# Two passes over k in a weight product: high halves first, then low halves

**Trace summary.** How to read it: one execution, slowest core, us unless ns; L and a number is a source line. 1 busy time by engine, 2 the same in 40 slices (tenths; PEclk the granted TensorE clock), 3 DMA queues, 4 the chain that set the end, 5 groups by cost and what they waited for, 6 DMA issues and landing times.

```text
span 2847.7 us, 32326 instructions
## 1 busy us (share of the span) xinstructions
PE 2726.4 (96%) x13194; PEld 2212.5 (78%) x13194; DVE 1396.3 (49%) x2121; ACT 1041.1 (37%) x1623; POOL 210.9 (7%) x187
## 2 busy tenths in 40 slices
PE   4999899999999999999998999999999989999998
PEld 3887788888776667888887888878877768888887
DVE  7687477773455554555435333244334344533322
ACT  3576432222456564332323223232234432322321
POOL 1000100000104341000110000000001000100000
PEclk9999999999999999999999999999999979999999
DMA  7433155564210001223332232322222112223231
GB/s 265 145 119 104 60 171 190 171 200 133 100 52 16 23 8 59 95 91 102 96 98 68 95 102 92 95 82 96 97 75 89 67 37 97 83 95 100 91 102 56
DMA packets 78548, 278.88 MB, mean 98 GB/s; under 512 B 8560, under 2 KB 10928, under 8 KB 78144
## 3 DMA queue, kind: packets, MB, share of 16 engines
q1 hardware_dynamic: 78400, 276.82, 29.7%
HBM read 274.69 MB, written 2.10 MB: 97 GB/s over the span
## 4 chain that ended last, share of the span: by engine, by line
PE 90%; DVE 5%; ACT 3%; issue 1%; DMA 1%; DVEq 0%; SPq 0%; ACTq 0%
PE bank L497 25%; PE bank L499 25%; PE bank L498 25%; PE bank L882 2%; PE bank L560 1%; PE bank L561 1%; PE bank L562 1%; DVE h_lo_f L1638 1%; PE bank L863 1%; PE bank L845 1%; DVE ada_acc L1571 1%; DVE w_lo L1548 1%; PE bank L453 1%; PE bank L889 1%; PE bank L687 1%
## 5 line engine op out<-in xcount | busy, mean ns | idle before, releaser
L497 PE MATMUL bank<-h_hi,w_hi 128*128 128x512 f32 (+1 forms) x2256 | 877.1, 389 | 23.6 <-DVE h_lo L1648 16.8
L498 PE MATMUL bank<-h_lo,w_hi 128*128 128x512 f32 (+1 forms) x2256 | 867.6, 385 | 0.0
L499 PE MATMUL bank<-h_hi,w_lo 128*128 128x512 f32 (+1 forms) x2256 | 867.3, 384 | 0.0
L1548 DVE TENSOR_TENSOR w_lo<-raw,w_hi 128x1024 fp32r<-128x1024 f32 (+2 forms) x430 | 526.4, 1238 | 519.3 <-ACT w_hi L1028 519.0
L1028 ACT ACTIVATE w_hi<-raw 128x1024 fp32r<-128x1024 f32 (+2 forms) x430 | 435.0, 1032 | 407.8 <-PE bank L499 352.2
L497 PEld LDWEIGHTS bank<-h_hi,w_hi 128*128 128x128 f32 x2256 | 428.2, 190 | 111.7 <-DVE h_lo L1648 20.9
L499 PEld LDWEIGHTS bank<-h_hi,w_lo 128*128 128x128 f32 x2256 | 428.0, 190 | 84.0
L498 PEld LDWEIGHTS bank<-h_lo,w_hi 128*128 128x128 f32 x2256 | 428.4, 190 | 82.2 <-issue 0.2
L497 PE MATMUL bank<-mid_hi,w_hi 128*128 128x512 f32 (+1 forms) x792 | 294.1, 371 | 0.0
L498 PE MATMUL bank<-mid_lo,w_hi 128*128 128x512 f32 (+1 forms) x792 | 293.1, 370 | 0.0
L499 PE MATMUL bank<-mid_hi,w_lo 128*128 128x512 f32 (+1 forms) x792 | 293.0, 370 | 0.0
(11 more groups left out here) (313 smaller groups left out, 3026.1 us busy)
## 6 DMA issues: line engine op xcount, KB each, us to landing
raw<-in_ada SPq DMA_DIRECT2D x96, 512.0 KB, 4.6
raw<-in_up SPq DMA_DIRECT2D x88, 512.0 KB, 3.6
raw<-in_bup SPq DMA_DIRECT2D x88, 512.0 KB, 3.5
raw<-in_down SPq DMA_DIRECT2D x32, 512.0 KB, 3.8
raw<-in_bdown SPq DMA_DIRECT2D x32, 512.0 KB, 3.6
raw<-in_b_conv SPq DMA_DIRECT2D x24, 512.0 KB, 3.4
raw<-in_down SPq DMA_DIRECT2D x16, 384.0 KB, 3.1
raw<-in_bdown SPq DMA_DIRECT2D x16, 384.0 KB, 3.1
```

The source lines that it names most:

```text
L497: e.matmul(out[:, tokens], hi[:, ws], x_hi, start=first and i == 0, stop=False)
L498: e.matmul(out[:, tokens], hi[:, ws], x_lo, start=False, stop=False)
L499: m = e.matmul(out[:, tokens], lo[:, ws], x_hi, start=False, stop=last and i == nk - 1)
L1548: e.tensor_tensor(w_lo[q % SPLIT_SLOTS][:, 0:n], raw[slot][:, 0:n], hi.bitcast(F32), ALU.subtract).then_inc(weights_lo.up(q), 1)
```

**Old kernel.**

| what | value |
|---|---|
| time, median of 3 runs | 2849.55 us (2847.29 to 2850.58) |
| profiled execution, its own time | 2849.42 us |
| span of the profiled execution | 2847.7 us |
| mean granted TensorE clock | 0.979 |
| PE busy | 2726.4 us (96%), 13194 matmuls |
| PEld (weight loads) busy | 2212.5 us (78%) |
| DVE busy | 1396.3 us (49%) |
| ACT busy | 1041.1 us (37%) |
| chain that ended last | PE 90%, DVE 5%, ACT 3% |

**Task.**

```python
def conv_ffn(h, w_up, conv_w, conv_b, w_down):
    a, v = jnp.split(h @ w_up, 2, axis=-1)
    ...
    return (jax.nn.silu(a) * v) @ w_down

def swiglu(x, w_gu, w_down):
    g, u = jnp.split(x @ w_gu, 2, axis=-1)
    return (jax.nn.silu(g) * u) @ w_down

# layer 0: rmsnorm, hgrn2 mixer, conv_ffn; layer 1: rmsnorm, nsa mixer, conv_ffn
# second block: rmsnorm, swiglu; rmsnorm, hybrid mixer (conv + gated linear attention); rmsnorm, swiglu
# each mixer: (h @ w_in) -> a token mixer -> (o @ w_out)
```

**Patch.**

`multiply` runs over the steps of k twice. The first pass does the two matmuls with the high half of the weights, and waits for the high half of the unit and for `h(k)`. The second does the one with the low half, and waits for the low half of the unit. The matmuls are the same ones, as many as before, and the signal that the product is done stays on the last of them. The work that a caller slips in between (`between`, the matmuls of the next mean of squares) stays at its step of the first pass.

```diff
             def multiply(outs, qs, tokens, src, ready, k0, nk, first, last, keys, between=None, w0=0):
-                for i in range(nk):
-                    k = k0 + i
-                    ws = slice((w0 + i) * P, (w0 + i + 1) * P)
-                    if between is not None and i == between[0]:
-                        between[1]()
-                    for out, q, key in zip(outs, qs, keys):
-                        hi, lo = w_hi[q % SPLIT_SLOTS], w_lo[q % SPLIT_SLOTS]
-                        w.wait_ge(*weights_lo(q))
-                        w.wait_ge(*ready(k))
-                        x_hi, x_lo = (t[:, tokens] for t in src(k))
-                        e.matmul(out[:, tokens], hi[:, ws], x_hi, start=first and i == 0, stop=False)
-                        e.matmul(out[:, tokens], hi[:, ws], x_lo, start=False, stop=False)
-                        m = e.matmul(out[:, tokens], lo[:, ws], x_hi, start=False, stop=last and i == nk - 1)
-                        if i == nk - 1:
-                            m.then_inc(filled.up(*key), 1)
-                            filled.also("unit", q)
+
+                for low in (False, True):
+                    for i in range(nk):
+                        k = k0 + i
+                        ws = slice((w0 + i) * P, (w0 + i + 1) * P)
+                        if between is not None and not low and i == between[0]:
+                            between[1]()
+                        for out, q, key in zip(outs, qs, keys):
+                            hi, lo = w_hi[q % SPLIT_SLOTS], w_lo[q % SPLIT_SLOTS]
+                            x_hi, x_lo = (t[:, tokens] for t in src(k))
+                            if low:
+                                w.wait_ge(*weights_lo(q))
+                                m = e.matmul(out[:, tokens], lo[:, ws], x_hi, start=False, stop=last and i == nk - 1)
+                                if i == nk - 1:
+                                    m.then_inc(filled.up(*key), 1)
+                                    filled.also("unit", q)
+                            else:
+                                w.wait_ge(*weights_hi(q))
+                                w.wait_ge(*ready(k))
+                                e.matmul(out[:, tokens], hi[:, ws], x_hi, start=first and i == 0, stop=False)
+                                e.matmul(out[:, tokens], hi[:, ws], x_lo, start=False, stop=False)
```

**After the run.** The edit hardly moved the run time (+0.46%).

The kernel takes 2862.14 us (median of 4 runs, 2861.02 to 2864.87) against 2849.88 us before: 12.3 us more, a ratio of 1.0046 with a 95% interval of 1.0029 to 1.0064. The profiled execution has a span of 2863.1 us at a mean granted TensorE clock of 0.982; before, it was 2847.7 us at 0.979. The profiled execution is the slowest of the four, so the two traces lie 15.4 us apart where the medians lie 12.3 apart.

What follows compares the result with a forecast made beforehand. TensorE, busy 96% of the span, was taken to bound the kernel. Losses after five norms, 6 to 7 us, less some tenths for earlier means of squares, gave 2849.5 + 6.3 = 2855.8 us, between 2849 and 2861.

Steps and rivals of the forecast that it cites:

- the price of the matmuls behind the last activation: After the last h of a product following a norm: each matmul of 256 columns takes 0.12 us.
- the sign of the effect of the means of squares: Means of squares are issued a little earlier, which takes some tenths of a us off the loss.
- the steady products keep their pace: Steady stretches, matmuls without a gap: number, size and operands stay, so the pace should stay; low-weight 384 against high 389 ns.
- the later wait for the low halves of the weights: TensorE's wait for low weight halves comes later; worth 0.6 us in the whole span, as units are split well ahead.
- the loss falls only in the second half of the tokens: Products after norms: the first half's delay is mostly absorbed waiting for the second half's first h; one loss per norm.
- Its size: Loss after the norms: four feed-forward stages at 1.4 to 1.7 us, the convolution's norm about 0.8; 6 to 7 us.
- The strongest way to the other side: Second half's h starts sooner, TensorE reaches the last h with nothing lost; with the 0.6 us wait, about 2847 us.

**Why the prediction missed.**

The forecast was 2855.8 us, 6.3 more than before, with 2861 as the upper end; the kernel took 2862.14, 12.3 more. The direction and the main mechanism were right. Two terms failed: the price of the matmuls behind the last activation, taken at full clock everywhere, and the sign of the effect of the means of squares.

The main cause of the measured 12.3 us is that, in the product that follows a norm, the low-weight matmuls of all steps now run after the last activation h has come, in the second half of the tokens. Before the change they filled time in which TensorE waits for the next h. With that half alone put back in the old order the kernel took 2849.56 us, ratio to before 1.0002 (0.9994 to 1.0011); with that half alone in the new order, and all else as before, it took 2858.96 us (1.0033). With 8 low-weight matmuls instead of 16 behind the last h it took 2856.81 us (1.0025), so the loss goes with their number. That half alone brought 8.8 us; some 3.5 are left for everything else.

**That the steady products keep their pace: right, as far as the runs resolve.** In the steady feed-forward products the distance between the traces of before and after stays within 0.1 us over 300 us and more. With two passes only in the products over all 512 tokens the kernel took 2851.89 us (1.0009, interval 1.0000 to 1.0018): 2.4 us more, 0.0 to 5.1 by the interval, of which no run shows the place.

**That the later wait for the low halves of the weights gives nothing: right.** It was worth 0.6 us in one place, which is gone from the waits of the changed kernel.

**That the loss falls only in the second half of the tokens: right, but only in part for the reason given.** The first half in two passes, with the second in the old order, cost nothing (2849.56 us). The reason given was that TensorE waits for the second half's first h anyway. The trace before has that wait in two of the five stages alone, 1.05 us in the second block's first feed-forward and 0.69 in the convolution. In the other three TensorE waits later, at step 4 of the second half (1.57, 0.56 and 1.29 us), and the delay is absorbed by then. In all five the last h ends as long after the product's first matmul as before, within 0.02 us.

**Its size, one loss of 1.4 to 1.7 us for each of four feed-forward stages and 0.8 for the convolution, put at 6 to 7 us: this term was mis-sized.** Its parts add up to 6.4 to 7.6, and it measured 9.3 us. I had priced every matmul at 0.12 us, from one place at full clock. But these matmuls now stand just behind a stretch in which TensorE was idle again and again, and there the granted clock can be at half. From the end of the last h_lo to the start of the next product, with the mean granted clock in that time:

| first product of | before, us | clock | changed, us | clock | more |
|---|---|---|---|---|---|
| feed-forward, layer 0 | 0.92 | 1.00 | 2.55 | 1.00 | 1.63 |
| feed-forward, layer 1 | 0.92 | 1.00 | 3.99 | 0.58 | 3.07 |
| first feed-forward, second block | 2.20 | 0.50 | 3.88 | 0.65 | 1.67 |
| convolution (one bank) | 0.93 | 0.50 | 2.36 | 0.50 | 1.42 |
| second feed-forward, second block | 1.01 | 1.00 | 2.55 | 1.00 | 1.52 |

Layer 0's feed-forward and the last one, at full clock, cost what was forecast. The second block's first feed-forward hit its forecast by luck: its end ran at half clock before the change as well. With the second half alone put back in the old order this end took 1.01 us at full clock, so against that the new order costs 2.87 us there. The rows of each engine's busy time for that end, before, changed and put back (window, its length, PE, PEld, DVE, ACT, POOL, PE clock, DMA share, GB/s):

```profile
1523.66:1525.86 2.20, 2.20 (x12) 2.20 (x11) 0.00 (x0) 1.24 (x2) 0.00 (x0) 0.50 0.41 160
```

```profile
1533.68:1537.56 3.88, 3.88 (x24) 3.88 (x23) 0.00 (x1) 0.85 (x1) 0.00 (x0) 0.65 0.22 89
```

```profile
1525.37:1526.38 1.01, 1.01 (x11) 1.01 (x11) 0.00 (x0) 1.00 (x2) 0.00 (x0) 1.00 0.77 316
```

Layer 1 holds most of the excess. In the changed kernel's windows its product reads so (columns as above):

```profile
1136.00:1150.70 14.70, 12.38 (x80) 11.43 (x80) 13.48 (x31) 9.41 (x20) 0.00 (x0) 0.88 0.12 36
1150.70:1154.10 3.40, 3.40 (x17) 3.27 (x16) 0.07 (x1) 0.85 (x1) 0.00 (x0) 0.50 0.01 5
1154.10:1160.00 5.90, 5.90 (x30) 4.98 (x30) 3.69 (x5) 1.98 (x3) 0.00 (x0) 1.00 0.02 3
```

and the timeline of the same kernel shows what ran in it:

```profile
1150.83 0.58 PE L506 MATMUL bank<-h_hi,w_hi 128*128 128x256 f32 x1
1151.21 0.42 PE L507 MATMUL bank<-h_lo,w_hi 128*128 128x256 f32 x1
1151.42 0.41 PE L506 MATMUL bank<-h_hi,w_hi 128*128 128x256 f32 x1
1151.64 0.41 PE L507 MATMUL bank<-h_lo,w_hi 128*128 128x256 f32 x1
1151.85 3.08 PE L499 MATMUL bank<-h_hi,w_lo 128*128 128x256 f32 x16
1154.76 0.39 PE L506 MATMUL bank<-h_hi,w_hi 128*128 128x512 f32 x1
```

The granted clock is 0.50 (1.2 GHz) from 1150.7 to 1154.1 us. PE was busy 12.38 of the 14.70 us before it, with waits for h in between; in the 3.40 us it is busy all the time, and then the clock is 1.00 (2.4 GHz). The 16 low-weight matmuls take 2.91 us, where the same code takes 1.92 in the last feed-forward stage, and the four high-weight ones before them 1.02, not 0.58. Together that is 1.4 us, nearly all of the excess of this stage. The Trainium skill, "TensorE: Matmul & The Clock Gate", "What's actually happening", says that the clock is gated to 1.2 or 2.4 GHz by how busy the array has lately been; the two levels and the recovery under steady work agree with this trace. In the convolution's product the changed kernel's timeline has the last step and its 8 low-weight matmuls at half clock as well:

```profile
1907.12 0.56 PE L506 MATMUL bank<-h_hi,w_hi 128*128 128x256 f32 x1
1907.48 0.41 PE L507 MATMUL bank<-h_lo,w_hi 128*128 128x256 f32 x1
1907.70 1.91 PE L499 MATMUL bank<-h_hi,w_lo 128*128 128x256 f32 x8
1909.40 0.63 PE L506 MATMUL bank<-h_hi,w_hi 128*128 128x512 f32 x1
```

The 8 take 1.70 us, 0.21 each. Of the 8, one stood behind the last h before too; the 7 that are new there are 1.5 us at 0.21 each, against my 0.8 at 0.12. The trace before showed this half clock already, 0.50 behind the last h of this product; I hadn't read it there.

**That an earlier mean of squares gives back some tenths: wrong, the sign was wrong.** In the last output of a stage the mean stays at step 4 of the first pass, which now is after 8 matmuls and no more after 12, so 4 more stand behind it (16 and no more 12 where one unit of weights is the whole product). TensorE stops at the mean until its operand has come, and what it could have done in that time stands behind it. With the mean moved to step 6, where as many matmuls stand behind it as before the change, three last outputs went back from 7.40, 17.65 and 7.28 us to the 6.93, 17.34 and 6.80 of the kernel before. So this costs 1.3 us, shown in the traces; in the time (2860.2 us) it isn't separated from the scatter. A further 2.9 us lies in the last output before layer 0's feed-forward. There TensorE idles before the mean until GpSimd has made a sum of squares, before and after the change:

```profile
337.99 0.70 PE L510 MATMUL bank<-h_hi_f,mean_d 128*128 128x256 f32 x2 [0.52 <-POOL h_hi_f L2194]
```

```profile
338.89 0.70 PE L515 MATMUL bank<-h_hi_f,mean_d 128*128 128x256 f32 x2 [2.32 <-POOL h_hi_f L2199]
```

In the first kernel the mean comes 4.93 us after the first matmul of the stretch, in the second 6.25, which is 1.3 of the 2.9 us. The other 1.6 lie behind the mean: 4 more matmuls, 0.5 us, and a granted clock of 0.50 where it was 1.00, the rest. With the mean moved to step 6 the clock stayed at 1.00 and the 1.6 us went, but not the 1.3. Neither the 1.3 us nor the clock can be put down to the order: a kernel whose matmuls are those of before up to this point took 9.97 us here against 8.82, and four kernels with the new order in this output took from 10.81 to 12.50. Why GpSimd's square comes earlier or later stays open.

**The strongest way to the other side**, a second half that starts sooner because the means come sooner: it didn't come about. The last h of the second half ends as long after the product's first matmul as before, and the stretch from the end of the last output to the first h is 11.8 us in all before and 12.0 after.

**What to carry to other kernels.**

Where a product consumes operands that are still being made, keep behind the last operand only the work that needs it; whatever needs only early operands belongs between the arrivals. Matmuls stay in the order of the program (the Trainium skill, "TensorE: Matmul & The Clock Gate", "Step-by-step: what each phase is for", says so, and the 16 low-weight matmuls behind the last h, most of whose operands had long been there, agree), so TensorE won't fill such a gap by itself. When work moves across a wait, count what stands behind it at every wait, those of slipped-in work too, and price it at both clocks unless the rows of that place settle which one it gets: behind waits a matmul of 256 columns took 0.21 us in some stages here and 0.12 in others. Reordering a loop whose operands all lie ready is nearly free: here it moved the time by 0.09% (0.00 to 0.18%).

**What the runs showed that I had not expected.**

A matmul of 512 columns starts 0.23 us after the one before it in every order tried: the same bank three times, two banks by turns, the same weights twice or new weights each time. The order of banks and of weights didn't matter.

Where the granted clock is low changes from kernel to kernel by a few microseconds, and moves stretches by as much as an edit does: the first product of the second block took 24.18 us before, and 22.98 with the second half of the tokens alone put back in the old order, though the order behind its last h was the same. So a difference of 1 or 2 us in the time of two such kernels proves little, and the stretch of the trace was the better judge.
